# The last third of a two-layer block in one program block: memory products beside the norms, late roots, last outputs by halves of the tokens

## The diff under test

The seven stages become one block, `tail_stage`, with one stream of units for the products up to the feed-forward.

- The memory's norm moves ahead, beside the SSD output product (`values_stage`). The order of units is: keys of head 0; output product of the mixture; all other keys and values; all queries; the attention's output product.
- The mixture's post-norm (`part`, `add`) and the following pre-norm run chunk by chunk on VectorE, GpSimd and ScalarE while TensorE makes the keys and values. Pre-norms split gain times x without the root (`take_hi`, `take_lo`); the root of x comes later, when the queries, and the gate and up products, leave PSUM.
- The last head's attention runs between chunks of the first two output tiles (`xo_chunks`).
- Output tiles 4 to 7 of the attention, the first gate and up tile, and output tiles 6 and 7 of the last down product are made for 256 tokens and then for the other 256, so that the norm of the first half runs beside the products of the second. The weights of the attention's four tiles and of the down product's two are loaded and split twice for this; the gate and up tile keep theirs (`keep`).
- The last norm and the store to HBM go by halves too.

The first attention, the scan and the first feed-forwards stay as they are.

```diff
+def multiply_tile(c, pe, i, k0, t, parts, cols=slice(0, S), norm=None, between=None, keep=False):
...
-            pe.matmul(out, hi, x_hi[:, j, 0:cols], start=first, stop=False)
-            pe.matmul(out, hi, x_lo[:, j, 0:cols], start=False, stop=False)
...
+            mm = multiply_chunk(c, pe, k, t, j, source, cols, p == 0 and j == 0, p == len(parts) - 1 and j == chunks - 1)
+            if j == chunks - 1 and not keep:
                 mm.then_inc(c.used, 1)
             if between is not None:
...
+def multiply_chunk(c, pe, k, t, j, source, cols, first, final):
+
+    (x_hi, x_lo), out = source, c.acc[t % 2][:, cols]
+    hi = c.w_hi[:, k % 2, j * P:(j + 1) * P]
+    lo = c.w_lo[:, k % 2, j * P:(j + 1) * P]
+    pe.matmul(out, hi, x_hi[:, j, cols], start=first, stop=False)
+    pe.matmul(out, hi, x_lo[:, j, cols], start=False, stop=False)
+    return pe.matmul(out, lo, x_hi[:, j, cols], start=False, stop=final)
...
+def values_stage(c, ctx, y, y_low, gates, part, memory):
...
         for g in range(KC):
-            multiply_tile(c, pe, 0, 2 * g, g, halves, norm=split if g == 0 else None)
+            multiply_tile(c, pe, 0, 2 * g, g, list(zip(high, low)), norm=Halves() if g == 0 else None)
+            if g == 4:
+                memory.on_tensor(pe)
 
...
+def cross_units(a):
+
+    heads = range(1, XA_HEADS)
+    order = ([("k", 0, e) for e in range(2)] + [("mo", t) for t in range(KC)] + [("v", 0, e) for e in range(2)]
+             + [(n, g, e) for g in heads for n in "kv" for e in range(2)]
+             + [("q", g, e) for g in range(XA_HEADS) for e in range(2)]
...
+def last_down_units(a, name, parts):
+
+    order = list(range(6)) + [6, 7, 6, 7]
+    return [(e - b, lambda i, t=t, b=b, e=e: a[name][t, :, b * P:e * P]) for t in order for b, e in parts]
...
+        def part(dve, n, j):
+            if j == 0:
+                dve.wait_ge(rooted_y, n + 1)
+            if n > 0 and j < 2 or j >= (2 if n == 0 else 4):
+                last = (n - 1, KC - 1 - (j + 1) % 2) if n > 0 and j < 4 else (n, j - (2 if n == 0 else 4))
+                dve.wait_ge(x_done[last[1] % 2], x_count(*last))
+            cols = norm_cols[n]
+            gain = (mix_post, xa_post, xa_post, ffn_post, ffn_post)[n]
+            dve.scalar_tensor_tensor(t_place(n, j), y[:, j, cols], vec(c, gain, j), root_y[:, cols],
+                                     ALU.mult, ALU.mult).then_inc(t_done, 1)
+
+        def add(eng, n, j):
+            eng.wait_ge(t_done, KC * n + j + 1)
+            at = c.x[:, j, norm_cols[n]]
+            eng.tensor_tensor(at, at, t_place(n, j), ALU.add).then_inc(x_done[j % 2], 1)
+
+        def take_hi(act, n, j):
+            act.wait_ge(x_done[j % 2], x_count(n, j))
+            gain = xa_pre if n == 0 else ffn_pre
+            act.activation(c.h_hi[:, j, norm_cols[n]], c.x[:, j, norm_cols[n]], ACT.Copy,
+                           scale=vec(c, gain, j)).then_inc(h_hi_done, 1)
+
+        def take_lo(dve, n, j):
+            dve.wait_ge(h_hi_done, KC * n + j + 1)
+            dve.wait_ge(x_done[j % 2], x_count(n, j))
+            gain, cols = xa_pre if n == 0 else ffn_pre, norm_cols[n]
+            dve.scalar_tensor_tensor(c.h_lo[:, j, cols], c.x[:, j, cols], vec(c, gain, j),
+                                     c.h_hi[:, j, cols].bitcast(F32), ALU.mult, ALU.subtract).then_inc(h_lo_done, 1)
+
+        def square_x(act, n, j):
+            act.wait_ge(x_done[j % 2], x_count(n, j))
+            x_sq.square(act, KC * n + j, c.x[:, j, norm_cols[n]])
+
+        def mean_of_y(pe, n, squares):
+            pe.wait_ge(y_sq.summed, squares)
+            pe.matmul(banks[n], c.ones[:], c.ssq[:, norm_cols[n]], start=True, stop=True).then_inc(mean_y, 1)
...
+            enter(cross)
+            att.start_pe(pe)
+            memory("k", 0, 0)
+            memory("k", 0, 1)
+            for n in range(KC):
+                unit(("mo", n), [heads], norm=Merged() if n == 0 else None)
+            memory("v", 0, 0)
+            mean_of_y(pe, 0, KC)
+            memory("v", 0, 1)
+            for g in range(1, XA_HEADS):
+                memory("k", g, 0, {5: [(turn_v, g - 1)]})
+                memory("k", g, 1)
+                memory("v", g, 0)
+                memory("v", g, 1)
+            for g in range(XA_HEADS):
+                if g == 0:
+                    unit(("q", 0, 0), h, {3: [(turn_v, XA_HEADS - 1)], 6: [(mean_of_x, pe, 0)]}, norm=Ready(h_lo_done, 0))
+                    unit(("q", 0, 1), h)
+                else:
+                    behind = {3: [(scores, g - 1, 0, 1)], 7: [(scores, g - 1, 2, 3)]}
+                    if g > 1:
+                        behind[1] = [(outputs, g - 2)]
+                    unit(("q", g, 0), h, behind)
+                    unit(("q", g, 1), h, {5: [(turns, g - 1, 0, 1)], 7: [(turns, g - 1, 2, 3)]})
+
+            last = XA_HEADS - 1
...
+                    wait_bank_free(c, pe, 0, k)
+                    pe.wait_ge(c.lo_done, c.unit + k + 1)
+                for j in chunks:
+                    pe.wait_ge(att.y_free, 2 + j + 1)
+                    mm = multiply_chunk(c, pe, k, k, j, heads, full, j == 0, j == KC - 1)
+                    if j == KC - 1:
+                        mm.then_inc(c.used, 1)
+
+            xo_chunks(0, (0, 1))
+            scores(last, 0, 1)
+            xo_chunks(0, (2, 3))
+            scores(last, 2, 3)
+            outputs(last - 1)
+            xo_chunks(1, (0, 1))
+            turns(last, 0, 1)
+            xo_chunks(1, (2, 3))
+            turns(last, 2, 3)
+            xo_chunks(0, (4, 5))
+            xo_chunks(1, (4, 5))
+            outputs(last)
+            xo_chunks(0, (6, 7))
+            xo_chunks(1, (6, 7))
+            for n in (2, 3):
+                unit(("xo", n), [heads])
+            for m in range(2):
+                for n in range(4, KC):
+                    unit(("xo", n, m), [heads], cols=HALVES[m])
+                    if m == 1 and n == 4:
+                        mean_of_y(pe, 1, 16)
+
+            enter(up_phase)
+            multiply_tile(c, pe, 0, 0, 0, h, HALVES[0], Ready(h_lo_done, KC), keep=True,
+                          between=lambda chunk: mean_of_y(pe, 2, 20) if chunk == 3 else None)
+            for n, m in ((1, 0), (0, 1), (1, 1)):
+                for j in range(KC):
+                    if n == 1 and m == 0 and j == 0:
+                        wait_bank_free(c, pe, 0, 1)
+                        pe.wait_ge(c.lo_done, c.unit + 2)
+                    if m == 1:
+                        pe.wait_ge(h_lo_done, 2 * KC + j + 1)
+                    mm = multiply_chunk(c, pe, n, n, j, (c.h_hi, c.h_lo), HALVES[m], j == 0, j == KC - 1)
+                if m == 1:
+                    mm.then_inc(c.used, 1)
+            mean_of_x(pe, 1)
+            with pe.Fori(1, FFC) as i:
+                multiply_tile(c, pe, i, 0, 0, h)
+                multiply_tile(c, pe, i, 1, 1, h)
+
+            enter(down_phase)
+            per = len(parts)
+            for n in range(6):
+                multiply_tile(c, pe, 0, n * per, n, sources, norm=None if n else Ready(hid_lo_done, 0))
+            for m in range(2):
+                for n in range(2):
+                    k = 6 + 2 * m + n
+                    multiply_tile(c, pe, 0, k * per, k, sources, HALVES[m],
+                                  between=lambda chunk: mean_of_y(pe, 3, 28) if (m, n, chunk) == (1, 0, 7) else None)
+            mean_of_y(pe, 4, 30)
...
+            def take_q(g, e):
+                k = places["q", g, e]
+                wait_tile(c, dve, 0, k)
+                if g == 0 and e == 0:
+                    dve.wait_ge(rooted_x, 1)
+                dve.tensor_tensor(q[:, g % 2, e, :], c.acc[k % 2][:], root_x[:], ALU.mult).then_inc(c.acc_free[k % 2], 1)
...
+            def steps(n, first, end):
+
+                for j in range(first, end):
+                    if j < KC:
+                        part(dve, n, j)
+                    if n > 0 and j % 2 == 0 and 0 < j <= KC:
+                        add(dve, n, j - 1)
+                    if n < 3 and j >= 2:
+                        take_lo(dve, n, j - 2)
...
+            for m, u in enumerate(order):
+                weights(u)
+                if 1 <= m < 1 + KC + 2:
+                    steps(0, m - 1, m)
+            for g in range(XA_HEADS):
...
+            for n in range(10):
+                for k in range(per * n, per * (n + 1) - 1):
+                    split_lo(c, dve, 0, k, True)
+                    if n == 8:
+                        steps(3, 0 if k == 8 * per else 3, 3 if k == 8 * per else 6)
+                wait_tile(c, dve, 0, per * (n + 1) - 1)
+                row, cols = n if n < 8 else n - 2, y_cols[20 + n]
+                dve.tensor_copy(y[:, row, cols], c.acc[n % 2][:, cols]).then_inc(c.acc_free[n % 2], 1)
+                if n in (7, 9):
+                    y_sq.gather(dve, 20 + n)
+                split_lo(c, dve, 0, per * (n + 1) - 1, True)
+                if n == 8:
```

(189 more changed lines are left out.)

513 lines of the change are left out of this document (372 added, 141 removed).

## What the kernel has to compute

```python
# x: [1, 512 tokens, 1024]; the layer's parts from the mixture's output product on
x = x + _rmsnorm(merged @ w_mix_out, mix_post_g)
q = _rmsnorm(x, xa_pre_g) @ xa_w_q                 # 4 heads of 256
k, v = split(_rmsnorm(mem, mem_norm_g) @ xa_w_kv)  # 256 memory tokens
o = softmax(q @ k.T / sqrt(256)) @ v               # each head by itself
x = x + _rmsnorm(o @ xa_w_o, xa_post_g)
g, u = split(_rmsnorm(x, ffn2_pre_g) @ ffn2_w_gu)  # 2816 features each
x = x + 0.5 * _rmsnorm((silu(g) * u) @ ffn2_w_down, ffn2_post_g)
```

## Where the time went without the edit

| | us |
|---|---|
| time, median of 3 runs (lowest to highest) | 2793.22 (2792.83 to 2796.24) |
| the profiled execution's time | 2792.17 |
| its span | 2790.1 |
| TensorE busy | 2636.1 (94% of the span) |
| VectorE, ScalarE, GpSimd busy | 1287.5, 1119.0, 186.5 |
| `split_lo` of a unit (L166), mean | 1.231 |
| `split_hi` of a unit (L155), mean | 1.047 |
| last down product's end, by the trace | 2770 |

### Its profile

The page is one execution under the profiler, slowest core; times in us unless marked ns, Lnnn a source line. Parts: engine busy times, 40 slices in busy tenths (PEclk is TensorE's granted clock), DMA queues, the critical chain, the costliest instruction groups (busy, mean ns, idle before and its releaser), DMA issues. The chain is left out here.

```text
span 2790.1 us, 33129 instructions
## 1 busy us (share of the span) xinstructions
PE 2636.1 (94%) x12124; PEld 2124.5 (76%) x12124; DVE 1287.5 (46%) x1782; ACT 1119.0 (40%) x1711; POOL 186.5 (7%) x114
## 2 busy tenths in 40 slices
PE   7998999999999999998799989999999799799997
PEld 5886777788888888886577777777777587588885
DVE  7554453344443344433444436666545533533333
ACT  5444553242232323322456526666523443323221
POOL 1000000010001000001100000111113200100000
PEclk9999999999999999999899999999999899899998
DMA  3212121222223322232212123333222132122232
GB/s 117 68 61 80 61 68 68 83 98 98 97 90 97 100 98 95 94 96 78 69 66 69 68 85 102 114 102 114 76 98 99 60 106 71 50 98 98 96 97 78
DMA packets 69490, 241.46 MB, mean 87 GB/s; under 512 B 7968, under 2 KB 8992, under 8 KB 69264
## 3 DMA queue, kind: packets, MB, share of 16 engines
q1 hardware_dynamic: 69392, 240.14, 26.1%
HBM read 237.94 MB, written 2.16 MB: 86 GB/s over the span
## 5 line engine op out<-in xcount | busy, mean ns | idle before, releaser
L166 DVE TENSOR_TENSOR w_lo<-w_raw,w_hi 128x1024 fp32r<-128x1024 f32 (+1 forms) x422 | 519.3, 1231 | 830.5 <-ACT w_hi L155 830.0
L193 PE MATMUL acc<-h_hi,w_hi 128*128 128x512 f32 x2128 | 858.8, 404 | 21.6 <-PEq L230 11.9
L155 ACT ACTIVATE w_hi<-w_raw 128x1024 fp32r<-128x1024 f32 (+1 forms) x422 | 441.6, 1047 | 1019.5 <-PE acc L195 1016.3
L195 PE MATMUL acc<-h_hi,w_lo 128*128 128x512 f32 x2128 | 835.3, 393 | 0.0
L194 PE MATMUL acc<-h_lo,w_hi 128*128 128x512 f32 x2128 | 835.1, 392 | 0.0
L193 PEld LDWEIGHTS acc<-h_hi,w_hi 128*128 128x128 f32 x2128 | 403.1, 189 | 124.5 <-issue 41.8
L195 PEld LDWEIGHTS acc<-h_hi,w_lo 128*128 128x128 f32 x2128 | 402.8, 189 | 86.9
L194 PEld LDWEIGHTS acc<-h_lo,w_hi 128*128 128x128 f32 x2128 | 403.4, 190 | 84.4 <-issue 5.0
L193 PE MATMUL acc<-6_hid_hi,w_hi 128*128 128x512 f32 x352 | 136.9, 389 | 0.0
L194 PE MATMUL acc<-6_hid_lo,w_hi 128*128 128x512 f32 x352 | 136.9, 389 | 0.0
L195 PE MATMUL acc<-6_hid_hi,w_lo 128*128 128x512 f32 x352 | 136.9, 389 | 0.0
(11 more groups left out here) (435 smaller groups left out, 3524.7 us busy)
## 6 DMA issues: line engine op xcount, KB each, us to landing
w_raw<-in_w_gu SPq DMA_DIRECT2D x132, 512.0 KB, 3.2
w_raw<-in_w_down SPq DMA_DIRECT2D x48, 512.0 KB, 3.5
w_raw<-in_w_ssd SPq DMA_DIRECT2D x40, 512.0 KB, 3.7
w_raw<-in_w_swa SPq DMA_DIRECT2D x28, 512.0 KB, 3.2
w_raw<-in_w_gla SPq DMA_DIRECT2D x24, 512.0 KB, 3.2
w_raw<-in_w_da SPq DMA_DIRECT2D x24, 512.0 KB, 3.2
w_raw<-in_w_ssd_out SPq DMA_DIRECT2D x24, 512.0 KB, 3.2
w_raw<-in_w_xa SPq DMA_DIRECT2D x24, 512.0 KB, 3.2
```

The costliest lines, as they stand in the source:

```text
L155: c.nc.scalar.activation(c.w_hi[:, k % 2, 0:chunks * P], c.raw[:, k % 2, 0:chunks * P], ACT.Copy).then_inc(c.hi_done, 1)
L166: c.nc.vector.tensor_tensor(c.w_lo[:, k % 2, 0:chunks * P], c.raw[:, k % 2, 0:chunks * P], c.w_hi[:, k % 2, 0:chunks * P].bitcast(F32), AL ...
L193: pe.matmul(out, hi, x_hi[:, j, 0:cols], start=first, stop=False)
L195: mm = pe.matmul(out, lo, x_hi[:, j, 0:cols], start=False, stop=final)
```

## A guess before measuring

TensorE was taken to bound the kernel wherever units stream, standing still or running at the lower clock where the change acts. Gains of 51 us less 10 us of costs gave 41 us, hence 2752 us, range 2732 to 2772.

## Measured

The edit saved 1.3% of the run time.

The changed kernel takes 2758.59 us (median of 4 runs, 2756.18 to 2760.70) against 2794.45 us before (median of 4, 2792.83 to 2796.24). The ratio is 0.9872, 95% interval 0.9857 to 0.9887: 35.9 us faster, where 41 were forecast. The time lies inside the range of 2732 to 2772.

The account below looks back on a forecast made before the run.

Parts of the forecast that it names:

- The main cause: First norm, after the mixture's last product: fourteen memory units beside it get back 20 us.
- 33 lost: Mixture's last product to the end of head 0's memory units, before the change: 11.5 us of matmuls fill 44.6 us.
- The pace of the covered units: Memory units beside the first norm: about every 4 us, not 2.9, as the norm's steps go between the splits.
- The merged sum: Around the split of the merged sum: 7 us are lost, and work put under it gets back 4 us.
- The last head: Last head's attention: TensorE idles 6 of 26 us, and the change gives 4 us.
- the chain in the query units: Query units: the closer chain from scores to turns costs about 3 us.
- The second norm: Around the second post-norm: about 32 of 42 us are lost, and the change gives 16 us.
- half of it hides behind half tiles: Second norm: half is covered by half tiles, the second half's root and eight steps stay exposed; gain 16 us.
- The end: Norm and store after the last product, 20.1 us: only half the columns are left, giving 7 us.
- All twenty narrow units: Half-width units: each needs a load and both splits in 2.9 us or less of TensorE time; cost about 7 us.
- The rival: All 34 narrow units take some 4.3 us, not 2.9, from blocked splits: 48 us go back, about 2795 us; no chance given.

## Looking back

### Why the prediction was right, and which terms were off

**The main cause** is what was forecast. Before, the post-norm of the mixture and the pre-norm of the attention ran with TensorE nearly empty and at the lower clock. The change puts fourteen of the sixteen memory units beside them. From the mixture's last product to the first query product 33.1 us beyond the memory units were lost, now 11.9: 21.2 us, where 20 were forecast. The run that shows it made all memory units ahead of the mixture's output product, in the same single block, with the same late roots and halves: 2780.2 us instead of 2758.6. So 21.6 of the 35.9 us hang on this order. What is left, some 14 us, is the rest of the change together. The 20 don't follow from the forecast's own numbers: fourteen units at 4 us take 56, 16 more than TensorE's 40, and 33 lost less 16 are 17. That the gain came out at 21 is owed to a mean of 3.7 us a unit, so the size was in part luck.

**The pace of the covered units** was put at about 4 us, for VectorE's steps between its splits. It was 3.7 in the mean and 4.6 in the middle. That the steps set it was right; the forecast did not see that GpSimd's work makes them longer. With GpSimd's sums of the squares of x cut to 8 columns the pace in the middle fell from 4.6 to 3.6 us, for the scaling step took 0.74 us instead of 1.78, and the stretch fell from 52.2 to 46.9 us.

**The merged sum**: 4 us forecast, 0.6 measured. Two memory units now stand ahead of it, but the block still opens with 4.6 us without a matmul (4.4 before), and the units behind the gap run partly at the lower clock: 8.1 us for two that take 5.8 at the upper one. The step that failed is that work under the split would remove the wait. The first products before and after:

```profile
2119.22 0.76 PE L193 MATMUL acc<-merged_hi,w_hi 128*128 128x512 f32 x1 [4.39 <-DVE merged_lo L340]
```

```profile
2126.29 0.55 PE L200 MATMUL acc<-mem_h_hi,w_hi 128*128 128x256 f32 x1 [4.63 <-PEq L232]
```

Before, the first high part of the merged sum began at 2117.72, already 2.9 us after the last product of the stage ahead, so at most 1.5 us of the 4.4 were the split's. The wait lies at the block's start, and that stayed.

**The last head and the chain in the query units**: 4 us gained and 3 lost, forecast as separate terms. Without the memory units, the way from the first query product to the attention's last output product fell from 133.0 to 125.6 us, though four output tiles in it are now made by halves. The forecast's 4 us for the last head fit: TensorE stood 6.1 us there before and stands 1.9 now, in two waits of 0.71 and 1.14 us. The three us of stalls between scores and turns did not come: through all query units TensorE is busy without a break. That term was wrong. The other 3 us of the gain were not forecast: before, TensorE waited once among the memory units of each of heads 1 to 3 for a split, and with these units moved out the waits are gone:

```profile
2232.84 0.36 PE L193 MATMUL acc<-mem_h_hi,w_hi 128*128 128x256 f32 x1 [1.01 <-DVE w_lo L166]
```

**The second norm**: 16 us forecast, 8.9 measured (41.8 to 32.9 us). The step that failed is "half of it hides behind half tiles". With output tiles, norm and first feed-forward tile all made whole the stretch took 38.0 us, the products ahead of it were 1.8 us quicker, and the kernel took 2759.0 us, the same. So 3.8 us of the gain come from the late root and the missing barriers together, and about 3.3 from the halves, which the total doesn't show. Much of what is missing is GpSimd again: with its sums at 8 columns the stretch took 25.5 us and the kernel 2750.9. VectorE's steps of 256 columns took 0.73 and 0.76 us in the mean, and 0.60 and 0.58 without the sums.

**The end**: 7 us forecast, 7.9 measured after the last product. But the narrow units of the last down tiles cost 9: their slots need high part, low part and load one after another, 2.9 to 3.7 us a unit by the loads seen, where TensorE needs 2.9 at most and 2.2 for the units of six chunks (18 matmuls at 0.12). All twenty narrow units were put at 7 us; the last twelve alone took 39 us instead of 30, and the eight output units cost 1.8. With the last outputs whole the kernel took 2758.75 us, so halving the end is worth nothing.

**What the prediction left out** is the SSD output stage. It took the memory's norm in and grew by 5.0 us. With six of GpSimd's seven passes cut down and ScalarE's table load of 1.28 us moved off the stage's start, both in one run, it fell from 99.7 to 95.1 us, and the kernel to 2754.3 us. The sum assumed that work on an engine that is nearly idle is free.

**The rival**, that all 34 narrow units would take 4.3 us, did not come about: fourteen took 3.7 on average (52.2 us), the eight output units 3.0, the last twelve 3.25. They are paced by the splits and the loads, but not that far.

The errors nearly cancel, and that the total came so close is in part luck. Forecast: 51 us of gains and 10 of costs. In the traces: 46.0 us of gains (0.6 + 21.2 + 7.4 + 8.9 + 7.9) and 14.9 of costs (8.0 + 5.0 + 1.9), 31.1 us; the 1.9 us lie in unchanged code, where the traces of the changed kernel and its six variants also scatter by 3.4 us.

How GpSimd lengthens VectorE's operations can be read from the rows. In the changed kernel the split of 2.30 us began at 2208.92, 1.23 us before GpSimd's residual add ended (2208.42 + 1.73), and took 1.07 us more than its 1.23 alone. The scaling step of 1.78 us began at 2211.15, 1.23 us before GpSimd's sum ended (2210.10 + 2.28), and took 1.04 more than 0.74. The split of 4.62 us began at 2100.37, 3.54 us before GpSimd's pass ended (2099.97 + 3.94), and took 3.39 more. Each is longer by what was left of the GpSimd operation, within 0.2 us.

The Trainium skill, page "SBUF — State Buffer", section "Who interferes with whom", says that a VectorE instruction with two SBUF inputs contends with a GpSimd instruction that reads SBUF, and that the port pair that the two engines share is an exclusive lock. The three cases just given agree with a lock, by which the later one waits for the other's end: VectorE's instructions in them have two tensors in SBUF, and they grew by 1.04 to 3.39 us with the rest of the GpSimd operation.

### What to carry to other kernels

Look for products that don't depend on a norm and put them beside it: here the order of the units gave 21.6 of 35.9 us. Halving tiles at a stage's end pays only if a narrow unit's weights can be supplied in its shorter time; where each slot needs two splits and a load in series, what the norm gains the products lose, unless the weights are kept. And a helper engine is not free for being idle: before GpSimd takes a sum or a norm, ask whether VectorE's critical operations read two SBUF tensors at that moment.

### What the runs showed of the hardware that was not expected

- VectorE's operations of one shape take two lengths. A step of 256 columns with two tensors in SBUF takes 0.47 us or, beside GpSimd, 0.94:

```profile
2377.32 0.94 DVE L2803 SCALAR_TENSOR_TENSOR h_lo<-x_res,small,h_hi 128x256 fp32r<-128x256 f32 x1
2378.19 0.47 DVE L2785 SCALAR_TENSOR_TENSOR 16_t<-part_attn,small,16_root_y 128x256 f32<-128x256 f32 x1
```

  GpSimd works until 2377.98 and again from 2378.74:

```profile
2376.21 1.77 POOL L2708 TENSOR_TENSOR 16_ssq_x<-16_ssq_x,19_sq 128x256 f32<-128x256 f32 x2
2378.74 0.84 POOL L2791 TENSOR_TENSOR x_res<-x_res,16_t 128x256 f32<-128x256 f32 x1 [0.76 <-DVE 16_t L2785]
```

- This lost time is counted as busy: in the first norm's stretch VectorE shows 42.1 of 52.0 us busy, and 33.9 of 47.1 with GpSimd's sums small. Part of a busy share can thus be waiting.
- The same load of one unit in the last tiles took 4.89 us in one trace and 3.44 in another, against a median of 3.2 in the steady feed-forward. The last tiles' time differed by 2.9 us between the two traces, and this load is 1.45 of them.
